# Alternating the high and low products, chunk by chunk, in the transposed gate and up projections

## The edit

The two loops over the chunks of a block become one. Before, all high matmuls of the call were issued and then all low ones; after, the low matmul of each chunk follows its high matmul. The matmuls, their operands, the waits and the semaphores are the same; the first instruction (high, chunk 0) and the last (low, last chunk) of each call stay where they were.

```diff
                 if chunks[0] == 0:
                     half_split(unit, j, i)
                 for k in chunks:
-                    first = pe.matmul(UV[c][:, j, :], whi_half(unit, j)[:, k * P:(k + 1) * P], acts[:, :, k, :],
-                                      start=k == 0, stop=False, skip_group_check=True)
+                    w = slice(k * P, (k + 1) * P)
+                    first = pe.matmul(UV[c][:, j, :], whi_half(unit, j)[:, w], acts[:, :, k, :], start=k == 0,
+                                      stop=False, skip_group_check=True)
                     if k == 0 and freed:
                         first.then_inc(unit_freed, freed)
-                for k in chunks:
-                    last = pe.matmul(UV[c][:, j, 0:SEQ], wlo_half(unit, j)[:, k * P:(k + 1) * P], act_hi[:, :, k, :],
-                                     start=False, stop=k == KD - 1, skip_group_check=True)
+                    last = pe.matmul(UV[c][:, j, 0:SEQ], wlo_half(unit, j)[:, w], act_hi[:, :, k, :], start=False,
+                                     stop=k == KD - 1, skip_group_check=True)
                 if chunks[-1] == KD - 1:
                     last.then_inc(block_done, 1)
```

## The program it belongs to

```python
def swiglu(t, w_gate, w_up, w_down):
    return (jax.nn.silu(t @ w_gate) * (t @ w_up)) @ w_down

for l in range(DEPTH):                                   # DEPTH = 2
    x = x + 0.5 * swiglu(rmsnorm(x, ffn1_norm[l]), ffn1_w_gate[l], ffn1_w_up[l], ffn1_w_down[l])
    ...                                                  # mixing part: projections, attention, output
    x = x + 0.5 * swiglu(rmsnorm(x, ffn2_norm[l]), ffn2_w_gate[l], ffn2_w_up[l], ffn2_w_down[l])
```

## Baseline

| | us |
|---|---|
| time before, median of 3 runs | 1004.84 |
| the three runs | 1011.65, 1000.98, 1004.84 |
| the profiled execution: its time | 1011.65 |
| its span in the profile | 1009.8 |
| TensorE matmuls busy (4976) | 965.1 |
| TensorE weight loads busy (4976) | 805.5 |
| VectorE busy | 640.1 |
| ScalarE busy | 522.0 |

### Profiler output for the unedited kernel

The page is one execution under the profiler, slowest core; times in us unless marked ns, Lnnn a source line. Parts: engine busy times, 40 slices in busy tenths (PEclk is TensorE's granted clock), DMA queues, the critical chain, the costliest instruction groups (busy, mean ns, idle before and its releaser), DMA issues. The chain is left out here.

```text
span 1009.8 us, 14481 instructions
## 1 busy us (share of the span) xinstructions
PE 965.1 (96%) x4976; PEld 805.5 (80%) x4976; DVE 640.1 (63%) x917; ACT 522.0 (52%) x982; POOL 45.3 (4%) x82
## 2 busy tenths in 40 slices
PE   5999999899899999999899999998998989999998
PEld 4888888778577788888778888886875768888886
DVE  5566666767666666666665666667675665666664
ACT  5555555554564555555544555555464654555552
POOL 2000000012101000000010000000120000000000
PEclk9999999999789999999999999998996999999999
DMA  8655555650034555555655555556400435555551
GB/s 296 209 192 193 190 187 187 212 183 1 21 105 146 189 192 191 192 190 190 195 193 168 188 187 188 190 191 214 133 1 21 146 133 192 192 191 187 187 189 61
DMA packets 45812, 166.98 MB, mean 165 GB/s; under 512 B 5168, under 2 KB 5168, under 8 KB 45776
## 3 DMA queue, kind: packets, MB, share of 16 engines
q1 hardware_dynamic: 44208, 160.98, 47.7%
q0 software_dynamic: 1424, 4.99, 1.5%
q10 hardware_dynamic: 144, 0.52, 0.1%
HBM read 165.42 MB, written 1.05 MB: 165 GB/s over the span
## 5 line engine op out<-in xcount | busy, mean ns | idle before, releaser
L686 DVE TENSOR_TENSOR wlo<-raw,whi 128x1024 fp32r<-128x1024 f32 x304 | 370.8, 1225 | 143.9 <-ACT whi L406 143.9
L1075 PE MATMUL UV<-acts,whi 128*128 128x512 f32 x1280 | 319.4, 391 | 0.0
L406 ACT ACTIVATE whi<-raw 128x1024 fp32r<-128x1024 f32 x304 | 317.2, 1050 | 3.8 <-DMA raw<-stream 3.7
L1075 PEld LDWEIGHTS UV<-acts,whi 128*128 128x128 f32 x1280 | 235.0, 188 | 45.2
L1080 PEld LDWEIGHTS UV<-acts,wlo 128*128 128x128 f32 x1280 | 175.2, 190 | 12.8
L1080 PE MATMUL UV<-acts,wlo 128*128 128x256 f32 x1280 | 179.1, 282 | 0.0
L1028 PE MATMUL A<-whi,ht_hi 128*128 128x512 f32 x352 | 141.9, 403 | 9.5 <-DVE ht_lo L744 9.5
L1031 PE MATMUL A<-wlo,ht_hi 128*128 128x512 f32 x352 | 140.6, 399 | 0.0
L1032 PE MATMUL A<-whi,ht_lo 128*128 128x512 f32 x352 | 139.4, 396 | 0.0
L454 ACT ACTIVATE ht_hi<-work 128x256 fp32r<-128x256 f32 x80 | 33.4, 418 | 130.1 <-DVE work L739 130.1
L1028 PEld LDWEIGHTS A<-whi,ht_hi 128*128 128x128 f32 x352 | 68.1, 194 | 22.9 <-DVE ht_lo L744 10.8
(11 more groups left out here) (140 smaller groups left out, 863.1 us busy)
## 6 DMA issues: line engine op xcount, KB each, us to landing
raw<-stream SPq DMA_DIRECT2D x304, 512.0 KB, 3.3
gain<-norm_gains POOLq DMA_DIRECT2D x8, 512.0 KB, 5.1
out<-x SPq DMA_DIRECT2D x2, 512.0 KB, 2.6
sgain<-small_gains POOLq DMA_DIRECT2D x2, 324.0 KB, 5.2
x<-x_in SPq DMA_DIRECT2D x1, 512.0 KB, 3.3
x<-x_in ACTq DMA_DIRECT2D x1, 512.0 KB, 8.9
cs<-rope POOLq DMA_DIRECT2D x1, 128.0 KB, 6.0
cgain<-col_gains POOLq DMA_DIRECT2D x2, 1.0 KB, 5.8
```

Of the source, the lines that this page charges most:

```text
L406: act.activation(whi_half(unit, half), raw[:, n % RAW, :], ACT.Copy).then_inc(hi_done, 1)
L686: dve.tensor_tensor(wlo_half(unit, half), raw[:, n % RAW, :], whi_half(unit, half).bitcast(F32), ALU.subtract).then_inc(split_done, 1)
L1075: first = pe.matmul(UV[c][:, j, :], whi_half(unit, j)[:, k * P:(k + 1) * P], acts[:, :, k, :], start=k == 0, stop=False, skip_group_check= ...
```

## Expected

The prediction took TensorE to bound the kernel, its matmuls busy for 96% of the span. Its sum, 160 blocks x 14 more switches x about 0 ns, was 0 us; it forecast 1003.5 us, between 998 and 1011 us.

## Measured

Run time went up by 0.76%.

The changed kernel is slower: 1005.37 us median (1002.7 to 1013.84, 20 runs) against 998.06 us for the kernel before, timed beside it (996.51 to 1012.42, 20 runs). Some executions of the kernel before, the profiled one among them, are slow ones with a lower granted clock (0.975, against 0.991 in the profile of the kernel after), so the ratio leaves them out and the two profiled spans are not compared. The ratio is 1.0076, 95% interval 1.0057 to 1.0095. The median of 1004.84 us that stood ahead of the prediction was that of three runs only; over twenty the kernel before is 7 us faster than that.

A forecast was written before the change was run, and what follows sets the result against it.

The forecast's parts named there:

- only the price of a switch between high and low counts: In a SwiGLU block, the change only moves switches between high and low matmuls: 16 where there were 2.
- Neither switch shows a price: At high-to-low and low-to-high switches, starts keep 227 and 120 ns; 14 more switches in 160 blocks add 0 us.
- The price of a chunk: In a bank, one high matmul at 227.5 ns and one low at 119 ns cost 346 ns; 1280 chunks, 443 us.
- The strongest way to slower: High weight loads stop overlapping when tiles alternate: 384 ns a chunk, 49 us more, 1054 us; slower by over 1%: 0.09.
- The long matmuls may hide the low loads better: Within the alternated chunks, low matmuls would start 114 ns apart, giving back 1280 x 5 ns = 6 us.
- 0.84 for within 1%: For the whole kernel's time, the chance given to a change of at most 1%, beside the forecast of 1003.5 us.

The follow-up runs named there:

- runs of eight: The grouped order of the kernel before: eight high matmuls, then eight low ones in a bank; 998.06 us beside the changed kernel.
- the order in twos: Against the changed kernel, two high matmuls, then their two low ones, four times in a bank; ratio 1.0009 to the kernel before, 998.01 us.
- runs of four: Against the changed kernel, four high matmuls, then their four low ones, twice in a bank; ratio 1.005 to the kernel before, 1002.59 us.
- in threes: Against the changed kernel, three high, then three low matmuls, two and two ending each bank; ratio 0.9984 to the kernel before, 999.21 us.

## Looking back

### Why the prediction was wrong

The main cause of the slowdown: TensorE starts its matmuls farther apart when a 256-column (narrow) matmul and a 512-column (wide) one take turns one by one. Grouped, a step of two banks and a down block comes back from narrow to wide matmuls twice and pays 20 ns each time; alternated, it comes back 16 times and pays 7.5 ns each time on average. 120 - 40 = 80 ns a step, over 80 steps 6.4 us, of a measured 7.3. With both matmuls made 512 columns wide and still alternated, the price was 0 ns in a step of 9973 ns. With the widths left alone, but all weights taken from one tile, it stayed at 80 ns (8387 ns a step, ratio 1.0063).

- *TensorE bounds the kernel where the change acts, and only the price of a switch between high and low counts.* Right. Instructions and the work of the other engines stayed, and 6.4 us of the loss lie between starts inside the banks. A switch of width is what is paid for, though, and not one of tile.
- *Neither switch shows a price, so the sum is 0 us.* This step failed. It read the distance across each switch: 227 ns from the last high to the first low, 120 ns from the last low to the first high. Both were right and neither holds the price. The price stands behind them: in the kernel before, after a run of lows, the first five highs are followed after 233, 236, 228, 233 and 231 ns instead of 226.7, 27.5 ns in all. The first two lows after a high give 7.5 ns back (113 and 119 ns instead of 120). Net 20 ns a return. It was to be seen in the trace of the kernel before as eight highs in 1.84 us after lows and 1.81 after a down block, and in the recorded lengths of two neighbouring groups of eight highs, 1.98 and 2.00 us; the sum used 1.82 and looked no further.
- *The price of a chunk (one high and one low matmul): 346 ns.* Right for the bank it was read from, which came after a down block, and too low for the step: the trace of the kernel before has 8307 ns where 346.7 ns a chunk and 226.7 ns a down matmul make 8267.
- *The strongest way to slower was weight loads that stop overlapping when the tiles alternate: 384 ns a chunk and 1054 us.* Right in direction only. A chunk took 353 ns. With both matmuls 256 columns wide and the tiles alternated, starts stayed 120 ns apart although a load is recorded as 0.19 us, so alternating tiles does not stop loads from overlapping.
- *The long matmuls may hide the low loads better, 6 us back.* Low matmuls did give back half of that: followed after 113, 117 and 120 ns in turn, they took 39 ns a step less than grouped, 3.1 us over 80 steps. High ones, followed after 233, 241 and 236 ns in turn, took 119 ns a step more, 9.5 us.
- *1003.5 us, and 0.84 for within 1%.* The measured ratio of 1.0076 lies within 1%, and 1005.37 us inside the range of 998 to 1011 us. That the time came so near is luck: the 1004.84 us it started from was 7 us too high, the price left out was 7 us, and the two errors cancel. The forecast was of a time 1.3 us below the 1004.84, for which the sum of 0 us has no term, and the kernel became slower, clear of the interval. Had the 20 ns been read, the estimate would have been 160 banks x 7 more returns x 20 ns = 22 us, over three times too much: alternated, a return costs 7.5 ns.

What stays open is the rule behind the price of a return. It is 20 to 21.5 ns for runs of eight and four, 7.7 for three, 3.3 for two and 7.5 for one; neither a fixed price, nor one for lone matmuls, nor one by odd and even lengths fits. What a return costs depends on more than the run just before it: in the order in twos, pairs of high matmuls that each follow a pair of low ones take 469 and 463 ns in turn. That width is the cause is shown; what inside TensorE makes it cost is not.

### What to carry to other kernels

Where matmuls of two widths share an accumulation and TensorE is the bound, the order of the widths is worth measuring: of the five orders here two were measurably slower (1.0076 alternated, 1.005 in runs of four) and two could not be told from the grouped one (1.0009 in twos, 0.9984 in threes). To price a reordering from a trace, add up starts over a whole period of the order, the matmuls after each switch included; the distance across the switch alone said 0 where the matmuls behind it held 20 ns. Busy time is no guide to it: it rose by 316 us for the two lines while the kernel lost 7.

### What the runs showed of the hardware

- A change of moving width can cost TensorE time though no idle time is recorded before either kind of matmul: 20 ns for each return to wide in runs of eight, 7.5 ns in strict alternation, 3.3 ns in twos. Changes of weight tile, PSUM bank, columns written, and pattern of the moving operand cost none at equal width: with both matmuls 512 columns wide all 44 starts of a step were 226.7 ns apart.
- After eight narrow matmuls the after-effect of a return lasts for five wide ones (233, 236, 228, 233, 231 ns, then 227), and is the same to 1 or 2 ns in step after step, and whether the wide ones go on in the other bank of the projections or in the down block's tile. After shorter runs it is not always five: in the down block it lasted for nine with runs of four and for two with runs of two or three.
- A float32r matmul at the full clock starts 226.7 ns after a 512-column one and 120 ns after a 256-column one, 13.3 ns above columns / 2.4 GHz in both. The Trainium skill, page "TensorE: Matmul & The Clock Gate", section "Back-to-back issue gap", gives 2.5 ns above the columns for an isolated warm matmul and says that in a stream of weight loads and matmuls this is too much at many columns, with 131 ns measured for 512. This case's trace, a stream with one load for each matmul, agrees with neither figure for this kind of matmul, and the trace decides.
- The next weight load starts with the running matmul: in the timeline of the changed kernel the 0.19 us load for a low matmul starts at 124.93 us, as does the high matmul before it. The Trainium skill, page "TensorE: Matmul & The Clock Gate", section "Step-by-step: what each phase is for", says that the next tile's weights load while the present matmul runs; the trace agrees.
